# Moving 103 of 150 weight rests, and two modulation rests, from VectorE to GpSimd

## The chip, the cores and the metric

One core of a Trainium2 chip runs the whole program. A time is device microseconds of one execution; lower is better. The kernel before took 1244.33 us, the median of three runs (1243.83 to 1247.04).

## The reference

Two transformer-like blocks run on 256 tokens of 1024 values in fp32. The first has an HGRN2 mixer and an RG-LRU mixer side by side and a gated feed-forward part with 2816 inner columns. The second has a modulation vector from `c`, retention and stick-breaking attention, and PEER: 8 heads choose 16 of 16384 experts for each token, and the rows of the chosen experts are gathered.

```python
h = h + jnp.einsum('bse,ed->bsd', mixed, w_out[l])
hn = rms_norm(h, ffn_norm_w[l])
gate, up = jnp.split(jnp.einsum('bsd,df->bsf', hn, w_gate_up[l]), 2, axis=-1)
h = h + jnp.einsum('bsf,fd->bsd', jax.nn.silu(gate) * up, w_down[l])
...
mod = jax.nn.silu(c) @ ada_w[layer] + ada_b[layer]      # 6 x 1024 values
...
u = expert_down[ib]                                     # gathered rows
a = jnp.einsum('pd,ped->pe', xb, u)
```

## The kernel before

The input lies transposed in SBUF: eight tiles of 128 features by 256 tokens. A weight matrix is cut in **units** of 128 x 1024 values (512 KB). The sync engine loads them in program order into a ring of 16 slots, `ring_sb`; a unit waits until the one 16 places before it is no longer needed.

TensorE computes in a reduced fp32 format (`F32R`), so each weight and each input is split in two. ScalarE copies a unit to that format, into one of six slots of `whi` (L852, "hi"). The **rest**, the unit minus its hi, is computed on VectorE into `ring_lo` (L1285). A product is then three matmuls for each 128 x 128 piece: hi by the input's hi (L403), hi by the input's rest (L406), and the weight's rest by the input's hi (L431, L432, L420, L608, L620). So TensorE needs a unit's hi first and its rest last. `HI`, `LOV` and `USED` are the semaphores' counters: hi made, rest made, unit used up.

Every engine has its order written out by hand. The same list of `groups` (pairs of units, mostly) tells ScalarE and VectorE which units to split at each `take`: six units may be held, so splitting runs some six units ahead of TensorE. The units that are split, `SPLIT`, are 150: numbers 0 to 31 for the first mixers, 32 to 97 for the feed-forward part (44 gate and up, 22 down), 98 to 133 for the second block, 134 to 149 for PEER's queries.

The stages, by the time at which they run: the first norm and HGRN2 and LRU projections until about 130 us, with a chain of chunk states (`state_step`, L1467) beside them; the output product and the second norm until 150; the feed-forward part until 344; sums and norm of the second block until 370; attention until 500; output product, norm and the first queries until 553; and from then on the **gather part**: GpSimd issues 256 gathers of rows (L1886), VectorE takes a dot product with each (L1834), TensorE adds up the second halves (L819, L822).

The feed-forward part is a loop over j: gate and up of j, then down of j - 2. VectorE multiplies there (L1584, L1586) and makes the rest of the result (`alo`, L1588). In the same loop VectorE sums the modulation: 48 units of `ada` each scaled by a value of silu(c) and added to `accm` (L1564, L1567: `ada_part`). When one of the six parts c = 0 to 5 of `accm` is complete, ScalarE makes its hi (L1032) and VectorE its rest (L1576); TensorE later sums them over the partitions (`ada_sums`, L634, L635). Parts 4 and 5 are complete last, at the end of the loop. In front of the down products of the last two units TensorE waits for both units' rests at once.

GpSimd has nothing to do before the first gather. Its arithmetic cannot be seen in this kernel.

## Time and profile before

| | |
|---|---|
| median of the runs | 1244.33 us |
| profiled execution, own time | 1247.04 us |
| its span | 1245.2 us |
| TensorE busy | 84% |
| VectorE busy | 71% |
| ScalarE busy | 36% |
| GpSimd busy | 23% |
| mean granted TensorE clock | 0.925 |

The span is the part of the execution between the first and the last instruction of the trace; the durations below all come from this one execution. A busy TensorE is not one at its peak, since matmuls are pipelined: how many of them begin in a stretch says more. The granted clock is 1.00 at 2.4 GHz and 0.50 at 1.2 GHz. What ended an engine's idle time stands in brackets in the timeline.

### The profile page before, as it was taken

Reading aid. Unit: us, or ns where it says so; the run is one execution under the profiler, and the core shown is the slowest. Engines: PE = TensorE matmul, PEld = TensorE weight load, DVE = VectorE, ACT = ScalarE, POOL = GpSimd, SP = SyncE. Lnnn points to the kernel's source line nnn. Section 1 sums busy time; section 2 is a strip of 40 time slices with the busy share of each in tenths; the row PEclk is TensorE's granted clock in tenths of the full one; section 3 lists DMA queues with packets and bytes.
Section 4 is the critical chain, followed back from the end, with each engine's and each line's share of the span. In section 5 each row is a group of like instructions: output and inputs, shape, how many; then the busy total and the mean of one; then the engine's idle time right before and its main releaser. Section 6 shows DMA issues by size and latency. Waiting matters only on the chain.

```text
span 1245.2 us, 14506 instructions
## 1 busy us (share of the span) xinstructions
PE 1045.2 (84%) x5192; PEld 737.9 (59%) x5192; DVE 885.6 (71%) x1820; ACT 443.0 (36%) x840; POOL 291.3 (23%) x260
## 2 busy tenths in 40 slices
PE   6999999999989999978789666976778667966887
PEld 6988999999988776877464232332333223422333
DVE  6977689897784773677656776677766776677453
ACT  5635554543446544544322222222212221222110
POOL 0000000000000000011345344533454445533630
PEclk9998999999979999989899788987898889987999
DMA  9432469898824322129599999999999999999993
GB/s 358 171 145 77 136 249 363 330 331 311 286 92 170 118 85 94 42 93 396 209 381 424 421 422 421 421 422 421 420 423 422 421 421 421 421 422 422 420 422 137
DMA packets 67751, 378.59 MB, mean 304 GB/s; under 512 B 7520, under 2 KB 7776, under 8 KB 34912
## 3 DMA queue, kind: packets, MB, share of 16 engines
q0 software_dynamic: 36864, 268.45, 52.1%
q1 hardware_dynamic: 29952, 107.12, 23.7%
q10 hardware_dynamic: 864, 2.10, 0.5%
q8 instruction: 42, 0.69, 0.2%
q14 instruction: 29, 0.24, 0.0%
HBM read 376.59 MB, written 1.05 MB: 303 GB/s over the span
## 4 chain that ended last, share of the span: by engine, by line
PE 43%; DMA 23%; DVE 22%; issue 6%; ACT 5%; POOL 1%; SPq 0%; ACTq 0%; DVEq 0%; POOLq 0%
DMA ring_sb<-in_peer,idsb 10%; PE pb L819 8%; PE pb L822 7%; DMA x_rows<-in_peer,idsb 7%; PE pb L403 7%; PE pb L406 7%; DMA whi_rows<-in_peer,idsb 4%; PE pb L431 4%; DVE ring_lo L1285 4%; ACT whi L852 1%; PE pb L608 1%; DMA arena<-in_peer,idsb 1%; DVE arena L1776 1%; DVE arena L1771 1%; DVE arena L1774 1%
## 5 line engine op out<-in xcount | busy, mean ns | idle before, releaser
L1886 POOL DMA_INDIRECT ring_sb<-in_peer,idsb x140 | 158.5, 1132 | 754.3 <-DVE idsb L1816 553.1
L403 PE MATMUL pb<-xhi,whi 128*128 128x256 f32 x928 | 242.3, 294 | 8.5 <-ACT arena L1224 6.4
L1834 DVE CUSTOM_DVE_ANT_0 ring_sb<-ring_sb,arena 128x1024 f32<-128x1024 f32 x140 | 169.7, 1225 | 96.7 <-DMA ring_sb<-in_peer,idsb 96.7
L406 PE MATMUL pb<-xlo,whi 128*128 128x256 f32 x928 | 235.0, 287 | 0.7 <-DVE xlo L1746 0.3
L819 PE MATMUL pb<-ring_sb,arena 128*128 128x512 f32 x280 | 154.3, 634 | 66.1 <-ACT arena L1239 66.1
L1285 DVE TENSOR_TENSOR ring_lo<-ring_sb,whi 128x1024 fp32r<-128x1024 f32 x150 | 175.8, 1221 | 43.2 <-ACT whi L852 43.2
L403 PEld LDWEIGHTS pb<-xhi,whi 128*128 128x128 f32 x928 | 180.3, 194 | 14.4 <-ACT arena L1224 6.7
L406 PEld LDWEIGHTS pb<-xlo,whi 128*128 128x128 f32 x928 | 180.3, 194 | 5.3 <-issue 3.3
L852 ACT ACTIVATE whi<-ring_sb 128x1024 fp32r<-128x1024 f32 x150 | 149.3, 1047 | 11.6 <-DMA ring_sb<-in_w_down 5.3
L822 PE MATMUL pb<-ring_sb,arena 128*128 128x512 f32 x280 | 149.1, 615 | 0.0
L1232 ACT ACTIVATE arena<-arena 128x4 f32<-128x4 f32 x64 | 13.1, 205 | 375.0 <-DVE arena L1834 375.0
L819 PEld LDWEIGHTS pb<-ring_sb,arena 128*128 128x128 f32 x280 | 55.5, 203 | 137.4 <-issue 137.4
L1239 ACT ACTIVATE arena<-cs,arena 128x128 f32<-128x128 f32 x256 | 81.8, 390 | 50.4 <-DVE arena L1841 47.5
L822 PEld LDWEIGHTS pb<-ring_sb,arena 128*128 128x128 f32 x280 | 56.0, 200 | 73.3 <-issue 73.3
L431 PE MATMUL pb<-xhi,ring_lo 128*128 128x256 f32 x644 | 93.6, 286 | 1.3 <-DVE ring_lo L1285 1.3
L431 PEld LDWEIGHTS pb<-xhi,ring_lo 128*128 128x128 f32 x644 | 85.0, 194 | 1.6 <-DVE ring_lo L1285 1.6
L819 PE MATMUL pb<-whi_rows,arena 128*128 128x512 f32 x96 | 54.1, 647 | 35.7 <-ACT arena L1239 35.7
L1834 DVE CUSTOM_DVE_ANT_0 whi_rows<-whi_rows,arena 128x1024 f32<-128x1024 f32 x48 | 58.3, 1227 | 36.1 <-DMA whi_rows<-in_peer,idsb 35.3
L1886 POOL DMA_INDIRECT whi_rows<-in_peer,idsb x48 | 54.6, 1137 | 67.0 <-PE pb L822 61.1
L819 PEld LDWEIGHTS pb<-whi_rows,arena 128*128 128x128 f32 x96 | 19.4, 208 | 62.1 <-issue 62.1
L819 PE MATMUL pb<-x_rows,arena 128*128 128x512 f32 x64 | 35.0, 629 | 24.3 <-ACT arena L1239 24.3
L1834 DVE CUSTOM_DVE_ANT_0 x_rows<-x_rows,arena 128x1024 f32<-128x1024 f32 x32 | 38.9, 1227 | 21.4 <-DMA x_rows<-in_peer,idsb 21.3
(320 smaller groups left out, 1748.1 us busy)
## 6 DMA issues: line engine op xcount, KB each, us to landing
ring_sb<-in_ada SPq DMA_DIRECT2D x48, 512.0 KB, 5.3
ring_sb<-in_w_gu SPq DMA_DIRECT2D x44, 512.0 KB, 6.8
ring_sb<-in_w_in SPq DMA_DIRECT2D x40, 512.0 KB, 5.6
ring_sb<-in_w_down SPq DMA_DIRECT2D x22, 512.0 KB, 5.6
ring_sb<-in_w_out SPq DMA_DIRECT2D x16, 512.0 KB, 3.5
ring_sb<-in_w_q SPq DMA_DIRECT2D x16, 512.0 KB, 4.6
ring_sb<-in_peer,idsb POOLq DMA_INDIRECT x140, 20.2
ring_sb<-in_w_iv SPq DMA_DIRECT2D x4, 512.0 KB, 15.5
```

The source lines that it names most:

```text
L403: e.matmul(o, hi_w(u)[:, c], xh(k), start=start, stop=False, skip_group_check=skip)
L406: e.matmul(o, hi_w(u)[:, c], xl(k), start=False, stop=False, skip_group_check=skip)
L431: e.matmul(o, lo_w(u)[:, kc(k)], hi_of(k), start=False, stop=False)
L608: mm = e.matmul(o, lo_w(u)[:, kc(n)], ah_of(k), start=False, stop=False, skip_group_check=True)
L819: mm = e.matmul(pb[4 + 2 * tile][:, :], dgr[col % 16], o[:, 1024:1536], start=begin, stop=end)
L822: e.matmul(pb[5 + 2 * tile][:, :], dgr[col % 16], o[:, 1536:2048], start=begin, stop=end).then_inc(*PU.up(("row", col)))
L852: e.activation(hi_w(u), slot(u), ACT.Copy).then_inc(*HI.up(u))
L1232: e.activation(ae[:, i * R:i * R + R], aa[:, i * R:i * R + R], ACT.Gelu).then_inc(*AD.up(("gelu", i)))
L1239: e.activation(dgr[col % 16], c_("ident"), ACT.Copy, scale=ae[:, col:col + 1]).then_inc(*AD.up(("dg", col)))
L1285: e.tensor_tensor(lo_w(u), slot(u), hi_w(u).bitcast(F32), SUB).then_inc(*LOV.up(u))
L1834: e.tensor_tensor_reduce(o, o, h2t[tile], 1.0, 0.0, MUL, ADD, aa[:, col:col + 1]).then_inc(*VD.up(("dot", i, j) if j < R - 1 else ("dot", i)))
L1886: e.indirect_dma_start(rows_at[s], None, peer, bass.IndirectOffsetOnAxis(ap=idsb[:, col:col + 1], axis=0)).then_inc(s_row[s], 16)
```

## The change

Three of four rests (by a unit's place in `SPLIT`) are computed on GpSimd instead of VectorE, except those of the query weights, which all stay on VectorE, and those of the three groups that follow the feed-forward part, which all go to GpSimd. The rests of modulation parts 4 and 5 go to GpSimd too. A unit's rest is then announced by `LOG` or by `LOV`, and who needs it waits for the one that applies. VectorE waits once, ahead of the attention part, for GpSimd's two modulation rests.

```diff
+        g_att = len(groups)
         U_sq = pairs([unit(w_in2[16 + i]) for i in range(4)])
...
+        on_pool = {u: i % 4 != 3 and u not in U_wq for i, u in enumerate(SPLIT)}
+        on_pool |= {u: True for g in groups[g_att:g_att + 3] for u in g}
...
         def rest_of(u):
-            return LOV.at(u)
+            return (LOG if on_pool[u] else LOV).at(u)
...
-                    e.wait_ge(*VM.at(("lo", n)))
+                    e.wait_ge(*(VM if n < 4 else GM).at(("lo", n)))
...
             def split(new):
                 for u in new:
-                    e.wait_ge(*HI.at(u))
-                    e.tensor_tensor(lo_w(u), slot(u), hi_w(u).bitcast(F32), SUB).then_inc(*LOV.up(u))
+                    if not on_pool[u]:
+                        e.wait_ge(*HI.at(u))
+                        e.tensor_tensor(lo_w(u), slot(u), hi_w(u).bitcast(F32), SUB).then_inc(*LOV.up(u))
...
             e.wait_ge(*VR.at("cos"))
+            for c in range(4, 6):
+                e.wait_ge(*GM.at(("lo", c)))
             take(U_sq[0:2])
...
         def pool(e):
+            def rests(us):
+                for u in us:
+                    if on_pool[u]:
+                        e.wait_ge(*HI.at(u))
+                        e.tensor_tensor(lo_w(u), slot(u), hi_w(u).bitcast(F32), SUB).then_inc(*LOG.up(u))
+
+            def ada_rest(c):
+                e.wait_ge(*AM.at(("hi", c)))
+                e.tensor_tensor(accl[:, c * 1024:(c + 1) * 1024], accm[:, c * 1024:(c + 1) * 1024],
+                                acch[:, c * 1024:(c + 1) * 1024].bitcast(F32), SUB).then_inc(*GM.up(("lo", c)))
+
+            rests(SPLIT[:nsplit[U_dn[NF - 2]]])
+            for c in (4, 5):
+                ada_rest(c)
+            rests(SPLIT[nsplit[U_dn[NF - 2]]:])
```

GpSimd's instructions from its start, before: it goes straight to the gathers, whose rows land in the ring and in two spare places.

```order
L1907 UNCONDITIONAL_BRANCH [waits barrier_Pool_Activation_PE_DVE_SP_gather]
L1886 DMA ring_sb<-in_peer,idsb 128x2048 [waits s_unit_used,s_dve_ids]
L1886 DMA ring_sb<-in_peer,idsb 128x2048 [waits s_unit_used] x3
L1886 DMA arena<-in_peer,idsb 128x2048 [waits s_x_rest]
L1886 DMA xn<-in_peer,idsb 128x2048 [waits s_act_query]
L1886 DMA ring_sb<-in_peer,idsb 128x2048 [waits s_pe_rows] x4
```

And after the change (the lines of the code are up to 23 higher there; `s_hi_split` is the semaphore that counts `HI`):

```order
L1930 UNCONDITIONAL_BRANCH [waits barrier_Pool_Activation_PE_DVE_SP_gather]
L1886 ISA
L1886 TENSOR_TENSOR ring_lo<-ring_sb,whi 128x1024 [waits s_hi_split] x72
L1890 TENSOR_TENSOR more_lo<-arena,more_lo 128x1024 [waits s_act_mod] x2
L1886 TENSOR_TENSOR ring_lo<-ring_sb,whi 128x1024 [waits s_hi_split] x31
L1909 DMA ring_sb<-in_peer,idsb 128x2048 [waits s_unit_used,s_dve_ids]
L1909 DMA ring_sb<-in_peer,idsb 128x2048 [waits s_unit_used] x3
```

All rests stand ahead of the gathers: 72 of units, the two of the modulation (`more_lo`), and 31 more, of which the first two are those of the last down units.

On VectorE, the last two passes of the feed-forward loop and the first sums behind it, before:

```order
L1588 TENSOR_TENSOR alo<-arena,ahi 128x256
L1567 SCALAR_TENSOR_TENSOR arena<-ring_sb,small,arena 128x1024 x2
L1285 TENSOR_TENSOR ring_lo<-ring_sb,whi 128x1024 x2
L1584 TENSOR_TENSOR arena<-pb,arena 128x256
L1586 TENSOR_TENSOR arena<-arena,pb 128x256
L1588 TENSOR_TENSOR alo<-arena,ahi 128x256
L1576 TENSOR_TENSOR more_lo<-arena,more_lo 128x1024
L1567 SCALAR_TENSOR_TENSOR arena<-ring_sb,small,arena 128x1024
L1285 TENSOR_TENSOR ring_lo<-ring_sb,whi 128x1024 x2
L1576 TENSOR_TENSOR more_lo<-arena,more_lo 128x1024 x2
L1600 TENSOR_TENSOR hT<-hT,pb 128x256 x2
L1306 TENSOR_SCALAR sq<-sq,small 128x256
```

The same stretch after the change:

```order
L1593 TENSOR_TENSOR alo<-arena,ahi 128x256
L1571 SCALAR_TENSOR_TENSOR arena<-ring_sb,small,arena 128x1024 x2
L1589 TENSOR_TENSOR arena<-pb,arena 128x256
L1591 TENSOR_TENSOR arena<-arena,pb 128x256
L1593 TENSOR_TENSOR alo<-arena,ahi 128x256
L1581 TENSOR_TENSOR more_lo<-arena,more_lo 128x1024
L1571 SCALAR_TENSOR_TENSOR arena<-ring_sb,small,arena 128x1024
L1605 TENSOR_TENSOR hT<-hT,pb 128x256 x2
L1310 TENSOR_SCALAR sq<-sq,small 128x256
```

Four rests of units and two of the modulation have gone from this stretch; the sums of `hT` follow the last modulation step directly.

On TensorE, where the last down products begin (`ahi` and `alo` are the feed-forward result and its rest), before:

```order
L406 MATMUL pb<-alo,whi 128x256
L608 MATMUL pb<-ahi,ring_lo 128x256
L403 MATMUL pb<-ahi,whi 128x256 [waits s_hi_split,s_rest_split,s_glu_rest,s_glu_hi]
L406 MATMUL pb<-alo,whi 128x256
L620 MATMUL pb<-ahi,ring_lo 128x256
L403 MATMUL pb<-ahi,whi 128x256
```

And after the change:

```order
L409 MATMUL pb<-alo,whi 128x256
L611 MATMUL pb<-ahi,ring_lo 128x256
L406 MATMUL pb<-ahi,whi 128x256 [waits s_hi_split,s_rest_gpsimd,s_glu_rest,s_glu_hi]
L409 MATMUL pb<-alo,whi 128x256
L623 MATMUL pb<-ahi,ring_lo 128x256
L406 MATMUL pb<-ahi,whi 128x256
```

The products are the same in the same order; the wait in front of them is now for GpSimd's counter.

## Rows read from the trace of the kernel before

**Rows 1.** Page, first section: busy time of each engine.

```profile
PE 1045.2 (84%) x5192; PEld 737.9 (59%) x5192; DVE 885.6 (71%) x1820; ACT 443.0 (36%) x840; POOL 291.3 (23%) x260
```

**Rows 2.** Busy time by stretch: us, then busy (count) by engine, clock, DMA share, GB/s.

```profile
210.00:240.00 30.00, 30.00 (x252) 30.00 (x252) 27.41 (x33) 15.16 (x20) 0.00 (x0) 1.00 0.92 338
```

**Rows 3.** Groups by line: names, shapes, count | busy us, mean ns | idle before, releaser.

```profile
L1285 DVE TENSOR_TENSOR ring_lo<-ring_sb,whi 128x1024 fp32r<-128x1024 f32 x150 | 175.8, 1221 | 43.2 <-ACT whi L852 43.2
L852 ACT ACTIVATE whi<-ring_sb 128x1024 fp32r<-128x1024 f32 x150 | 149.3, 1047 | 11.6 <-DMA ring_sb<-in_w_down 5.3 <-DMA ring_sb<-in_w_in 2.7 <-PE pb L608 1.7
L1567 DVE SCALAR_TENSOR_TENSOR arena<-ring_sb,small,arena 128x1024 f32<-128x1024 f32 x42 | 51.9, 1280 | 0.0
L1564 DVE TENSOR_SCALAR arena<-ring_sb,small 128x1024 f32<-128x1024 f32 x6 | 4.2, 748 | 0.0
L1588 DVE TENSOR_TENSOR alo<-arena,ahi 128x256 fp32r<-128x256 f32 x22 | 9.4, 425 | 10.6 <-ACT ahi L1046 10.6
```

**Rows 4.** Timeline of VectorE and GpSimd in the gather part; L1834's min/median/max ns.

```profile
678.62 1.23 DVE L1834 CUSTOM_DVE_ANT_0 xn<-xn,arena 128x1024 f32<-128x1024 f32 x1 [0.81 <-DMA xn<-in_peer,idsb]
683.58 1.23 DVE L1834 CUSTOM_DVE_ANT_0 ring_sb<-ring_sb,arena 128x1024 f32<-128x1024 f32 x1 [1.25 <-DMA ring_sb<-in_peer,idsb]
678.47 0.94 POOL L1886 DMA_INDIRECT x_rows<-in_peer,idsb  x1 [0.30 <-issue]
683.66 1.96 POOL L1886 DMA_INDIRECT ring_sb<-in_peer,idsb  x1 [0.52 <-issue]
L1834 DVE CUSTOM_DVE_ANT_0 x_rows<-x_rows,arena x32: 1219/1224/1299, 662.7 to 1230.0; 128x1024 f32<-128x1024 f32 x32
```

**Rows 5.** Timeline of VectorE and TensorE at the start: start us, us, what.

```profile
14.82 0.48 DVE L1322 SCALAR_TENSOR_TENSOR xn<-hT,vv,rstd 128x256 f32<-128x256 f32 x1
16.49 0.28 PE L420 MATMUL pb<-xhi,ring_lo 128*128 128x256 f32 x1
```

**Rows 6.** Timeline of TensorE and VectorE at two waits of the mixers.

```profile
52.28 1.09 PE L515 MATMUL pb<-cs,arena 128*128 128x128 f32 x8 [1.26 <-DVE arena L1435]
105.17 2.35 DVE L1285 TENSOR_TENSOR ring_lo<-ring_sb,whi 128x1024 fp32r<-128x1024 f32 x2
108.61 1.73 PE L554 MATMUL pb<-arena 128*128 128x32 f32 x8 [2.54 <-DVE arena L1467]
```

**Rows 7.** Timeline of the three engines around the feed-forward part.

```profile
147.46 0.67 PE L461 MATMUL pb<-sq,cs 128*128 128x256 f32 x2 [1.51 <-DVE sq L1303]
161.70 2.36 DVE L1285 TENSOR_TENSOR ring_lo<-ring_sb,whi 128x1024 fp32r<-128x1024 f32 x2 [1.62 <-ACT whi L852]
175.35 0.86 PE L431 MATMUL pb<-xhi,ring_lo 128*128 128x256 f32 x5 [1.35 <-DVE ring_lo L1285]
331.05 2.35 DVE L1285 TENSOR_TENSOR ring_lo<-ring_sb,whi 128x1024 fp32r<-128x1024 f32 x2
338.09 0.28 PE L620 MATMUL pb<-ahi,ring_lo 128*128 128x256 f32 x1
339.67 1.99 ACT L1032 ACTIVATE more_lo<-arena 128x1024 fp32r<-128x1024 f32 x2
352.55 2.05 PE L461 MATMUL pb<-sq,cs 128*128 128x512 f32 x2 [3.47 <-DVE sq L1309]
354.39 1.91 PE L465 MATMUL pb<-sq,cs 128*128 128x512 f32 x2
```

**Rows 8.** Busy time by stretch, where TensorE's clock matters.

```profile
108.60:115.40 6.80, 6.79 (x32) 6.79 (x33) 3.85 (x7) 0.00 (x0) 0.00 (x0) 0.52 0.03 10
343.60:349.00 5.40, 5.40 (x50) 5.34 (x48) 5.25 (x14) 2.00 (x5) 0.00 (x0) 1.00 0.68 250
355.30:366.20 10.90, 10.90 (x50) 10.38 (x49) 9.47 (x19) 6.61 (x13) 0.00 (x0) 0.50 0.06 24
366.20:372.90 6.70, 6.70 (x50) 6.70 (x50) 5.17 (x15) 1.02 (x2) 0.00 (x0) 0.85 0.00 0
```

**Rows 9.** Timeline of TensorE at the third norm's sums.

```profile
530.66 0.67 PE L461 MATMUL pb<-sq,cs 128*128 128x256 f32 x2 [2.90 <-DVE sq L1303]
```

More of the change, by code:

```diff
@@ L202, in build @@
         s_row = [sem(f"s_row{i}") for i in range(15)]
-        HI, LOV, USED = (Steps(sem(n)) for n in ("s_hi_split", "s_rest_split", "s_unit_used"))
+        HI, LOG, LOV, USED = (Steps(sem(n)) for n in ("s_hi_split", "s_rest_gpsimd", "s_rest_vector", "s_unit_used"))
         XHI, XLO, GHI, GLO = (Steps(sem(n)) for n in ("s_x_hi", "s_x_rest", "s_glu_hi", "s_glu_rest"))
@@ L212, in build @@
         PG, AG, VG = (Steps(sem(n)) for n in ("s_pe_ffn", "s_act_ffn", "s_dve_ffn"))
-        PM, AM, VM = (Steps(sem(n)) for n in ("s_pe_mod", "s_act_mod", "s_dve_mod"))
+        PM, AM, VM, GM = (Steps(sem(n)) for n in ("s_pe_mod", "s_act_mod", "s_dve_mod", "s_pool_mod"))
         PS, AS, VS = (Steps(sem(n)) for n in ("s_pe_sb", "s_act_sb", "s_dve_sb"))
@@ L1118, in act @@
                     for c in range(6):
-                        e.wait_ge(*VM.at(("lo", c)))
+                        e.wait_ge(*(VM if c < 4 else GM).at(("lo", c)))
                 e.activation(half(sbq, i), pb[where["sq", i]][:, :], ACT.Copy).then_inc(*AS.up(("sq", i)))
@@ L1573, in ada_split @@
                     c = late.pop(0)
-                    o = accm[:, c * 1024:(c + 1) * 1024]
-                    e.wait_ge(*AM.at(("hi", c)))
-                    e.tensor_tensor(accl[:, c * 1024:(c + 1) * 1024], o, acch[:, c * 1024:(c + 1) * 1024].bitcast(F32),
-                                    SUB).then_inc(*VM.up(("lo", c)))
+                    if c < 4:
+                        o = accm[:, c * 1024:(c + 1) * 1024]
+                        e.wait_ge(*AM.at(("hi", c)))
+                        e.tensor_tensor(accl[:, c * 1024:(c + 1) * 1024], o, acch[:, c * 1024:(c + 1) * 1024].bitcast(F32),
+                                        SUB).then_inc(*VM.up(("lo", c)))
             for j in range(NF + 2):
```

3 lines of the change are left out of this document (2 added, 1 removed).

## The prediction

> **What bounds the kernel now.** I read the page's first section, the stages, the groups of instructions, and last the stretches where TensorE sat idle. TensorE is busy for 84% of the span, VectorE for 71%, GpSimd for 23% [rows 1], and GpSimd's share lies wholly in the last part: the rests are all on VectorE, 150 of them at 1.221 us, and each follows ScalarE's copy of 1.047 us [rows 3]. So the question is what TensorE waits for until the gather part. In the feed-forward part the answer is nothing: 252 matmuls in each 30 us at a granted clock of 1.00, in the stretch 210 to 240 us as in the others from 180 to 330 [rows 2], which is 119 ns each. A pass of that part (gate, up, down: 72 matmuls) takes 8.6 us, and a faster VectorE gives nothing there. Elsewhere TensorE waits for VectorE now and then: 1.26 us at 52.28, 2.54 at 108.61, 1.51 at 147.46, 1.35 at 175.35, 3.47 at 352.55, 2.90 at 530.66 [rows 6, 7, 9]. Together 13 us, 1% of the span: that, and a little clock, is all that a relieved VectorE can bring. From the first gather on nothing is changed; that part moves as one piece.
>
> **The price of a rest on GpSimd.** The trace has no arithmetic on GpSimd. From below: VectorE's 1.22 us for the same operation. From above: an engine that must fetch its two operands one after the other takes two passes, 2 x 1.047 = 2.09 by ScalarE's pace or 2 x 1.221 = 2.44 by VectorE's [rows 3]. I take 2.3, between the last two. The Trainium skill (GPSIMD Engine Reference, "3.1 Elementwise — side-by-side cycle accounting") has 4497 ns for a two-input operation of 2048 elements and lays it to one read port; by it a rest would be an estimated 2.25 us, which changes no step.
>
> **Whether it runs beside VectorE.** This decides the sign. The two engines meet in the gather part [rows 4]. GpSimd's descriptor instruction takes 0.94 us when it starts before VectorE's dot product (678.47 against 678.62). When it starts 0.08 us after one (683.66 against 683.58), it takes 1.96: it stood still until the dot product, which reads two SBUF operands, was through (684.81). The other way, the dot product, 1.224 us at the median, grows to 1.299 at most, since GpSimd reads only its few indices. So the two exclude each other for as long as one reads, and the later one waits for the whole of the earlier. A rest on GpSimd reads for about its whole 2.3 us. I therefore take it that every VectorE instruction with two SBUF operands, and the scaling of a whole tile too, waits for a running GpSimd rest, and the reverse; those with one operand in PSUM do not. The Trainium skill (SBUF — State Buffer, "Who interferes with whom") says the same of VectorE instructions with two SBUF inputs against a GpSimd instruction that reads SBUF: whoever starts first has the shared pair for the whole instruction. By that rule, the trace agrees with 1.96 against 0.94 us. Without it the sum is that of rival 1.
>
> **The change part by part.** Of the 150 rests 103 go to GpSimd (the 16 of the query weights stay, as does each fourth, but all six of the three groups after the feed-forward part go), and two of the six modulation rests. VectorE sheds 105 x 1.22 = 128 us of work and GpSimd takes on 105 x 2.3 = 242 us, in the order of the units.
>
> 1. Start. The first rest runs from 12.2 on GpSimd to 14.5. VectorE starts the norm at 14.82 [rows 5], by then GpSimd's second rest, ready at once, is at work or slips in behind one norm step, until 17.2. TensorE's first product with a rest went at 16.49, it goes near 18.5: +2.0.
> 2. To 52 us. VectorE has two dozen operations on four columns each here (L1401 to L1412), at 0.2 us in a chain. Each GpSimd rest that meets them holds the next for up to 2.3. Before that, one such wait delays the four-column inputs for ScalarE's exponentials, and ScalarE's copy of units 6 and 7 stands behind these; against it stand the rests that leave, four of 1.2 us in the chain ahead of the scan. Four rests fall in there: 4 x 2.3 - 4 x 1.2 = +4.4, and I take +4, between 0 (they miss the chain) and +7. In particular the 1.26 us wait at 52.28 does not go.
> 3. 52 to 160 us. The pair of rests at 105.17, 2.27 us, stands in front of the state step (L1467) whose end lets TensorE go on at 108.61 [rows 6]. They leave VectorE, but the first of them is now ready on GpSimd while the scan before them runs, takes the read side at 104.0, and the product after the scan (1.2 us) waits 2.3 for it: the state step comes as late as before. 0, between -4.6 (nothing in the way: 2.2 us, and 24 matmuls at 0.12 instead of 0.22 us, since the clock fell behind this wait, another 2.4) and +2.
> 4. Feed-forward part. The rests of it run from 161.70 [rows 7] until the last down products begin at 338.09: 176.4 us. In this time the two engines need the shared read side for 45 rests on GpSimd (103.5 us), 15 on VectorE (18.3), 42 modulation steps at 1.28 and 6 at 0.75 (58.3), 22 `alo` rests at 0.425 (9.4) and four modulation rests like the others (4.9) [rows 3]. Sum 194.4, 18.0 more than there is. TensorE waits for it, as the rests come last: +18. At 1.22 us a rest the sum is 146 and nothing is late; at 2.09 it is +8.5, at 2.44 +24.
> 5. End of that part. Before, the rests of the last two down units were done at 331.05 + 2.3 us, long before their use. Now they stand on GpSimd behind modulation rests 4 and 5, whose inputs ScalarE gives at 340.7 and 341.7 [rows 7]. Four rests from 340.7: 340.7 + 4 x 2.3 = 349.9, and TensorE stands from 338.1 to there, 11.8 us. (With 1.22 each: until 345.6; with 2.44: 350.5.) Then the clock is low, as it was in 355.3 to 366.2 (0.50) after 3.47 us of waiting [rows 7, 8]; behind the wait at 108.61 it took until 115.4 to come back. I take 6 us: 28 matmuls x 0.10 = 2.8 more (50 in 10.9 us [rows 8] are 0.218 each, against 0.119). TensorE then has its 48 down products (5.7), modulation sums (5.3), norm sums (352.55 to 356.3 before, at the low clock, so 1.9 at the high one), and the other modulation sums (5.3 instead of 10.9, as no idle time is left to lower the clock). 349.9 + 2.8 + 5.7 + 5.3 + 1.9 + 5.3 = 370.9. The 3.47 us at 352.55 are gone, for VectorE does without two pairs of rests ahead of its sums. But the four rests of the next units now meet VectorE's small steps and the norm: it starts at 371.6, and after eight norm steps, an estimated 0.8 each, and the last products the first pair ends near 378.9, against 372.9 before: +6. Bounds: -0.6 at 1.22 us a rest, +11 if the clock stays low through the first modulation sums.
> 6. Attention: where before two rests of 1.2 stood in line on VectorE, now 1.5 of 2.3 may block the pair: 0 (-1 to +5).
> 7. Third norm: only the pair 132, 133 leaves; the four rests behind it, of query weights, stay and set the wait at 530.66 [rows 9]. 0 (-1.8 to 0).
>
> Sum: 2 + 4 + 0 + 18 + 6 + 0 + 0 = +30. The profiled execution took 1247.04 us (span 1245.2), so 1277.0 there; on the median of the runs, 1244.33, it is 1274.3.
>
> **Rivals.**
> 1. The engines do not hold each other up: the index read may be a special case, since there is no GpSimd arithmetic in the trace. Then step 1 and 4 are 0, the waits at 52.28 (-1.3), 108.61 with its clock (-4.6), 147.46 (-1.5), most of 175.35 (-1.2) and 1.8 of 530.66 go, and at the feed-forward end the stall without the norm's delay leaves 376.6 against 372.9, +3.7. Sum -6.7: 1237.6, faster. For it: every rest on the page is far ahead of its use in the feed-forward part. Against it: the 1.96 us.
> 2. GpSimd's rest is short, 1.2 to 1.5 us, or the exclusion holds for less than the instruction. Step 4 is 0, step 5 about 0, steps 1 and 2 cost +2, gains of 3: about 1243, no change. Nothing in the trace speaks for the short rest.
> 3. The slower side: the stalls of step 4 come in pieces long enough to bring the clock down, as 2.54 us at 108.61 did. A pass at 0.50 takes 72 x 0.218 = 15.7 us instead of 9.5; in four of 20 passes that is +25 on top: 1299. It decides from one wait of 2.5 us on. Against it: spread over 20 passes the 18 us are 0.9 each.
>
> **How the numbers follow.** Forecast 0.68, rival 1 0.12, rival 2 0.10, rival 3 0.10. The forecast's own range is 1252 to 1292 (step 4 at 8.5 and 24, step 5 at 0 and 11, step 2 at 0 and 7). For 8 in 10 I leave out rival 1 and some of rival 3: 1246 to 1298. Under 0.3% (3.7 us) a measurement tells nothing from no change. Faster: rival 1 and a little of 2, 0.14. Within: half of rival 2, 0.05. Slower: the rest, 0.81.
>
> **What would show it.** On GpSimd rests of 2.1 to 2.5 us alone and longer ones where VectorE is at work; on VectorE modulation steps (1.28 in rows 3) whose mean grows by a microsecond; TensorE under 252 matmuls in 30 us in the feed-forward part; then about 12 us of TensorE idle ahead of the last down products, released by GpSimd; the gather part as long as before. I am wrong if VectorE's two-operand instructions keep their 1.22 and 1.28 us (rival 1), or if rests on GpSimd take well under 2 us.

## The result: 1307.28 us, 5.0% slower

The changed kernel took 1307.28 us in the median of four runs (1304.16 to 1308.26). The runs of the kernel before beside them have a median of 1244.08 (1242.96 to 1247.04), and the ratio is 1.0501, with a 95% interval of 1.0480 to 1.0521. Forecast were 1274.3 us and a range of 1246 to 1298. The sign was right. The loss is 63 us and not 30, and 1307.28 us lies outside the range.

Columns as in [rows 1, 3]: first the engines' busy time, from the page of the changed kernel.

```profile
PE 1058.2 (81%) x5192; PEld 747.9 (57%) x5192; DVE 914.7 (70%) x1715; ACT 442.3 (34%) x840; POOL 579.4 (44%) x365
```

Then the groups by line that answer to VectorE's four, and the new one of GpSimd.

```profile
L1886 POOL TENSOR_TENSOR ring_lo<-ring_sb,whi 128x1024 fp32r<-128x1024 f32 x103 | 281.0, 2752 | 285.6 <-ACT whi L855 285.6
...
L1289 DVE TENSOR_TENSOR ring_lo<-ring_sb,whi 128x1024 fp32r<-128x1024 f32 x47 | 93.5, 2002 | 27.9 <-ACT whi L855 27.9
...
L1571 DVE SCALAR_TENSOR_TENSOR arena<-ring_sb,small,arena 128x1024 f32<-128x1024 f32 x42 | 101.2, 2451 | 0.0
...
L1568 DVE TENSOR_SCALAR arena<-ring_sb,small 128x1024 f32<-128x1024 f32 x6 | 12.7, 2164 | 0.0
...
L1593 DVE TENSOR_TENSOR alo<-arena,ahi 128x256 fp32r<-128x256 f32 x22 | 15.6, 711 | 10.6 <-ACT ahi L1049 10.6
```

VectorE has shed 103 unit rests and is busier than before, 914.7 us for 885.6. The rests that it kept take 2.00 us at the mean instead of 1.221, the modulation steps (now L1571) 2.45 instead of 1.280, the scalings 2.16 instead of 0.748, and `alo` 0.71 instead of 0.425. None of these instructions was changed. TensorE too is busy for longer, 1058.2 us for 1045.2, with the same 5192 matmuls: its mean granted clock is 0.914, for 0.925 before. The extremes of VectorE's and GpSimd's instructions say how the two meet (count: shortest/median/longest in ns):

```profile
L1571 DVE SCALAR_TENSOR_TENSOR arena<-ring_sb,small,arena x42: 1271/3395/3440, 193.2 to 385.7; 128x1024 f32<-128x1024 f32 x42
...
L1591 DVE TENSOR_TENSOR arena<-arena,pb x22: 420/421/423, 184.0 to 382.7; 128x256 f32<-128x256 f32 x22
...
L1886 POOL TENSOR_TENSOR ring_lo<-ring_sb,whi x103: 2334/2570/3400, 12.2 to 579.3; 128x1024 fp32r<-128x1024 f32 x103
```

A rest alone on GpSimd takes 2.33 to 2.42 us. Half of the modulation steps take about 3.4 us, which is their own 1.28 and most of a rest. L1591, which stands between them in the same loop and reads one operand from PSUM, keeps its 0.42 us all 22 times.

How late each milestone comes, from the start times of the same instruction in both traces:

| milestone | before | after | late by | added |
|---|---|---|---|---|
| products behind the scan (L515, now L518) | 52.28 | 61.03 | 8.8 | 8.8 |
| sums of the second norm | 147.46 | 167.20 | 19.7 | 11.0 |
| first down product with a rest (L608, now L611) | 169.3 | 190.8 | 21.5 | 1.8 |
| the last of these | 337.7 | 383.1 | 45.4 | 23.9 |
| first product behind the norm with `xlo` | 366.56 | 421.06 | 54.5 | 9.1 |
| sums of the third norm | 530.66 | 590.92 | 60.3 | 5.8 |
| end of the span | 1245.2 | 1305.4 | 60.2 | -0.1 |

The gather part moved as one piece. All of the loss lies ahead of it, where GpSimd does the rests. TensorE's longer waits outside the feed-forward part, which answer to [rows 6, 7, 9]:

```profile
61.03 1.97 PE L518 MATMUL pb<-cs,arena 128*128 128x128 f32 x8 [7.39 <-DVE arena L1439]
64.43 3.46 PE L526 MATMUL pb<-arena 128*128 128x128 f32 x16 [1.43 <-DVE arena L1441]
...
79.50 0.47 PE L451 MATMUL pb<-whi,xhi 128*128 128x512 f32 x1 [3.40 <-DVE ring_lo L1289]
...
125.07 1.58 PE L557 MATMUL pb<-arena 128*128 128x32 f32 x8 [2.30 <-DVE arena L1471]
...
167.20 1.19 PE L464 MATMUL pb<-sq,cs 128*128 128x256 f32 x2 [3.34 <-DVE sq L1307]
...
397.06 0.55 PE L406 MATMUL pb<-ahi,whi 128*128 128x256 f32 x1 [13.64 <-POOL ring_lo L1886]
...
421.06 0.58 PE L409 MATMUL pb<-xlo,whi 128*128 128x256 f32 x1 [3.31 <-DVE xlo L1321]
```

Six of the seven name VectorE as the one that let TensorE go on, and one GpSimd (397.06, the two rests behind the modulation rests). In the feed-forward part, from 190.8 to 383.1 us, TensorE waits longest for rests that VectorE makes (us in total, times, longest):

```profile
PE pb L434 <- DVE ring_lo L1289: 14.2, 5, 4.1
```

For GpSimd's rests it waits 13.64 us at 397.06, and 0.2 us in all other places together. Elsewhere GpSimd's rests make VectorE late, and VectorE TensorE.

### The profile page after: what moved, and what is told of

It reads as the page before. It is cut to its first block, busy times and chain, and to the rows that moved or that the text cites. A ratio compares the mean times of both kernels' runs of the same rounds, so it can differ in the third digit from the quotient of the medians.

```text
span 1305.4 us, 14509 instructions
## 1 busy us (share of the span) xinstructions
PE 1058.2 (81%) x5192; PEld 747.9 (57%) x5192; DVE 914.7 (70%) x1715; ACT 442.3 (34%) x840; POOL 579.4 (44%) x365
## 4 chain that ended last, share of the span: by engine, by line
DVE 35%; PE 28%; DMA 21%; issue 7%; ACT 6%; POOL 3%; SPq 0%; ACTq 0%; DVEq 0%; POOLq 0%
DMA ring_sb<-in_peer,idsb 9%; DVE arena L1571 8%; PE pb L822 7%; DMA x_rows<-in_peer,idsb 7%; PE pb L825 6%; DVE ring_lo L1289 4%; DMA whi_rows<-in_peer,idsb 4%; PE pb L406 3%; PE pb L409 3%; ACT whi L855 2%; PE pb L434 2%; DMA arena<-in_peer,idsb 1%; POOL ring_sb L1909 1%; DVE arena L1783 1%; DVE xn L1326 1%
## 5 line engine op out<-in xcount | busy, mean ns | idle before, releaser
L1886 POOL TENSOR_TENSOR ring_lo<-ring_sb,whi 128x1024 fp32r<-128x1024 f32 x103 | 281.0, 2752 | 285.6 <-ACT whi L855 285.6
L406 PE MATMUL pb<-xhi,whi 128*128 128x256 f32 x928 | 246.4, 298 | 10.7 <-ACT arena L1227 6.9
L409 PE MATMUL pb<-xlo,whi 128*128 128x256 f32 x928 | 239.7, 291 | 6.0 <-DVE xlo L1321 3.3
L406 PEld LDWEIGHTS pb<-xhi,whi 128*128 128x128 f32 x928 | 183.7, 198 | 16.9 <-ACT arena L1227 7.1
L409 PEld LDWEIGHTS pb<-xlo,whi 128*128 128x128 f32 x928 | 183.8, 198 | 10.9 <-DVE xlo L1321 3.8
L1289 DVE TENSOR_TENSOR ring_lo<-ring_sb,whi 128x1024 fp32r<-128x1024 f32 x47 | 93.5, 2002 | 27.9 <-ACT whi L855 27.9
L1571 DVE SCALAR_TENSOR_TENSOR arena<-ring_sb,small,arena 128x1024 f32<-128x1024 f32 x42 | 101.2, 2451 | 0.0
L406 PE MATMUL pb<-ahi,whi 128*128 128x256 f32 x176 | 52.0, 295 | 17.4 <-POOL ring_lo L1886 13.6
```

Of the source, the lines that this page charges most:

```text
L406: e.matmul(o, hi_w(u)[:, c], xh(k), start=start, stop=False, skip_group_check=skip)
L409: e.matmul(o, hi_w(u)[:, c], xl(k), start=False, stop=False, skip_group_check=skip)
L1289: e.tensor_tensor(lo_w(u), slot(u), hi_w(u).bitcast(F32), SUB).then_inc(*LOV.up(u))
L1571: e.scalar_tensor_tensor(out=o, in0=slot(u), scalar=cs8[:, k:k + 1], in1=o, op0=MUL, op1=ADD).then_inc(*VM.up(("ada", n)))
L1886: e.tensor_tensor(lo_w(u), slot(u), hi_w(u).bitcast(F32), SUB).then_inc(*LOG.up(u))
```

## What happens where the two meet

Timeline of GpSimd and VectorE in the changed kernel behind the scan, where most of the second and third milestones' lateness begins:

```profile
60.55 15.96 POOL L1886 TENSOR_TENSOR ring_lo<-ring_sb,whi 128x1024 fp32r<-128x1024 f32 x6 [15.17 <-ACT whi L855]
...
60.90 3.39 DVE L1441 TENSOR_TENSOR arena<-arena 128x1024 f32<-128x1024 f32 x1
64.21 2.46 DVE L1446 TENSOR_SCALAR xn<-xn,vv 128x256 f32<-128x256 f32 x1
66.70 7.56 DVE L1450 SCALAR_TENSOR_TENSOR xn<-xn,vv 128x255 f32<-128x255 f32 x3
74.19 2.48 DVE L1446 TENSOR_SCALAR xn<-xn,vv 128x256 f32<-128x256 f32 x1
76.70 1.52 DVE L1450 SCALAR_TENSOR_TENSOR xn<-xn,vv 128x255 f32<-128x255 f32 x3
```

GpSimd has six rests in a row, from 60.55 to 76.51. In these 16 us VectorE gets six instructions done: a product (3.39 instead of 1.22), a scaling of 256 columns (2.46 instead of 0.41), three steps of the convolution (7.56 for three, 2.5 each instead of 0.5), another scaling (2.48). Each is let in when a rest ends. As soon as the rests are through, the same three steps take 1.52 together (76.70). So beside a row of rests a short instruction of VectorE takes as long as a rest, 2.5 us for 0.4 or 0.5.

## Experiments

All times are against the kernel before, run on the same chip beside them. The first ones split the change or move a part of it; then the disputed cost is measured by itself, and the dose is varied.

**Only the first mixers' rests on GpSimd**

```diff
-        on_pool = {u: i % 4 != 3 and u not in U_wq for i, u in enumerate(SPLIT)}
-        on_pool |= {u: True for g in groups[g_att:g_att + 3] for u in g}
+        on_pool = {u: i % 4 != 3 and i < 32 for i, u in enumerate(SPLIT)}
```

(Here, and in every kernel below that leaves only some rests of the mixers or of the feed-forward part on GpSimd, modulation rests 4 and 5 are back on VectorE. Where a diff shows one new line for `on_pool` alone, it replaces the same two lines.)

> Only the rests of the first mixers go to GpSimd (24 of the units 0 to 31); the feed-forward part, attention and the modulation rests stay on VectorE. Lock theory: each VectorE instruction with only SBUF operands that meets a GpSimd rest (2.36 us) waits for its end, and the loss of this part, 22.5 us in the changed kernel (TensorE's products at 158.6 us came at 180.8), stays and is handed on: 1244 + 22 = 1266 us, ratio 1.018. Rival, lateness: TensorE waits for rests that a slower engine hands over late, and nothing else; then nearly nothing of this part remains, since only 0.3 us of TensorE's waiting there is for GpSimd: 1244 to 1249.

Measured: 1264.73 us, ratio 1.0162 (1.0133 to 1.0191), +21. The second norm's sums begin at 167.08 and those of the next one at 373.31, 20.8 behind the 352.55 of [rows 7]: what these 24 rests cost is never given back. Lateness, the rival, falls.

**Only rests of the feed-forward part on GpSimd**

```diff
+        on_pool = {u: i % 4 != 3 and 32 <= i < 96 for i, u in enumerate(SPLIT)}
```

> Only rests of the feed-forward part go to GpSimd (48 of units 32 to 95); units 96 and 97, which the last down products wait for, the modulation rests and all others stay on VectorE. Lock theory: the part takes 23 us longer as in the changed kernel, and the 13.6 us wait in front of the last down products is gone: 1267 us, ratio 1.018. Rival, compounding: the loss there comes from a ring and splitting that were already late when the part began; then it is under 10 us here, since the part begins on time.

Measured: 1275.28 us, ratio 1.0255 (1.0221 to 1.0289), +32 where 23 were expected. Between the first and the last down product (168.6 to 361.7) the part takes 193.1 us, against 168.4 before and 192.3 in the changed kernel. So it loses the same 24 us when it begins on time, and compounding falls. More is lost behind it: TensorE waits 3.06 us in front of the last down products, on VectorE's `alo`, and 2.51 us at 389.81 behind the norm, where it did not wait before. The two parts make 21 + 32 = 53 of the 63 us; the other 10 belong to the rests that neither kernel moves, at the end of the loop and behind it.

**GpSimd's order at the end of the loop**

```diff
-            rests(SPLIT[:nsplit[U_dn[NF - 2]]])
+            rests(SPLIT[:nsplit[U_dn[NF - 1]] + 1])
             for c in (4, 5):
                 ada_rest(c)
-            rests(SPLIT[nsplit[U_dn[NF - 2]]:])
+            rests(SPLIT[nsplit[U_dn[NF - 1]] + 1:])
```

> As the changed kernel, but GpSimd does the rests of units 96 and 97 ahead of the two modulation rests instead of behind them. Queue theory: they are ready before the last down products begin, the 13.6 us wait of TensorE goes, and the clock does not fall behind it: 1307 - 13 = 1294 us, ratio to the kernel before 1.040. Rival: the rests are late because ScalarE's hi of these units is late, or because the modulation sums then wait instead: under 5 us are won, 1302 or more.

Measured: 1302.80 us, ratio 1.0481 (1.0448 to 1.0514): 4.5 us won against the changed kernel, and not 13. The intervals of the two ratios overlap, so the gain rests on the two traces as well (spans of 1301.3 and 1305.4 us). It is as small as the rival said, for a cause that the rival did not name. Its trace (TensorE, then VectorE):

```profile
387.42 0.55 PE L406 MATMUL pb<-ahi,whi 128*128 128x256 f32 x1 [3.75 <-DVE alo L1593]
...
404.80 2.05 PE L464 MATMUL pb<-sq,cs 128*128 128x512 f32 x2 [4.64 <-DVE sq L1313]
...
392.68 2.29 DVE L1307 TENSOR_TENSOR sq<-sq 128x256 f32<-128x256 f32 x1
394.89 2.59 DVE L1313 SCALAR_TENSOR_TENSOR sq<-sq,small 128x256 f32<-128x256 f32 x1
```

The last down products begin at 387.42 instead of 397.06, 9.6 us earlier, as the wait of 13.64 has shrunk to 3.75. But then GpSimd's next four instructions, the two modulation rests and two rests of units, 389.9 to 399.7, lie beside VectorE's sums for the norm (L1307, L1313: 2.3 to 2.6 us instead of 0.42 and 0.48), TensorE waits 4.64 for them at 404.80, and at the third norm's sums (586.65 for 590.92) 4.3 us are left of the 9.6. In the changed kernel the second norm's sums come after the rests, since TensorE's long wait had put them off: one delay had covered the other.

**The same without the rests that meet the norm**: order as above, and the six units 98 to 103 on VectorE.

```diff
-        on_pool = {u: i % 4 != 3 and u not in U_wq for i, u in enumerate(SPLIT)}
-        on_pool |= {u: True for g in groups[g_att:g_att + 3] for u in g}
+        on_pool = {u: i % 4 != 3 and u not in U_wq and not 98 <= i < 104 for i, u in enumerate(SPLIT)}
```

> As the kernel with GpSimd's order changed (1302.8 us), and the six rests behind the feed-forward part (units 98 to 103) back on VectorE. That kernel began the last down products 9.6 us earlier than the changed one, but only 4.2 us of it were left at the end of attention, as its rests then met the sums and steps of the second norm (L1307, L1313, L1326, L1321, each held 1.2 to 2.1 us). If this is where it went: 5 to 7 us come back, 1297 us. If VectorE's own rests delay the norm as much: no change, 1303.

Measured: 1297.62 us, ratio 1.0438 (1.0404 to 1.0471), 5.2 us below the last. The wait for the norm's sums is 2.78 us instead of 4.64, the one behind the norm 1.11 instead of 3.15. These two are 3.9 us of what the kernel before this one had lost again. The second modulation rest still lies beside the start of the sums.

**Each GpSimd rest in four pieces**

```diff
-                        e.tensor_tensor(lo_w(u), slot(u), hi_w(u).bitcast(F32), SUB).then_inc(*LOG.up(u))
+                        for p in range(4):
+                            op = e.tensor_tensor(lo_w(u)[:, p * 256:(p + 1) * 256], slot(u)[:, p * 256:(p + 1) * 256],
+                                                 hi_w(u)[:, p * 256:(p + 1) * 256].bitcast(F32), SUB)
+                        op.then_inc(*LOG.up(u))
```

> As the changed kernel, but each GpSimd rest of a unit is four instructions of 256 columns. Lock theory: a waiting VectorE instruction is let in after a piece of some 0.6 us instead of 2.36, so the chain of short operations of the mixers loses 5 to 8 us instead of 22; in the feed-forward part the sum of both engines' work stays, and with it its 23 us, and the 13.6 us wait stays: 1307 - 15 = 1292 us. Rival, GpSimd is only slow and late: four instructions for one change nothing or add their overhead, 1307 to 1315. Rival, all of the loss is the waiting time of single instructions: feed-forward loss falls too, 1275.

Measured: 1279.39 us, ratio 1.0280 (1.0250 to 1.0309): 28 us won with nothing moved and more instructions on the slower engine. That lies between the 1292 us expected and the 1275 of the rival that lays all of the loss to single waits. Shortest, median and longest of a modulation step and of a piece:

```profile
L1571 DVE SCALAR_TENSOR_TENSOR arena<-ring_sb,small,arena x42: 1279/1757/1765, 177.7 to 364.0; 128x1024 f32<-128x1024 f32 x42
...
L1887 POOL TENSOR_TENSOR ring_lo<-ring_sb,whi x412: 717/742/1773, 12.6 to 558.4; 128x256 fp32r<-128x256 f32 x138
...
L611 PE MATMUL pb<-ahi,ring_lo x160: 278/283/420, 180.4 to 362.7; 128*128 128x256 f32 x160
```

Four pieces alone are 4 x 0.717 = 2.87 us of GpSimd, half a microsecond more than one rest, but a modulation step now waits for one piece: 1.76 us at the median instead of 3.40. The first down product comes 11 us late instead of 21.5, the feed-forward part takes 182.3 us, 14 more than before instead of 24. The wait in front of the last down products stays (13.21). So most of the trouble outside that wait is not that a rest is late or slow, but how long VectorE is shut out at a time.

The next two measure the disputed cost: all rests on VectorE, and on GpSimd work that no one waits for.

**Reads for nobody**

```diff
         def pool(e):
+            e.wait_ge(s_cst, 16)
+            done = 0
+            for i, u in enumerate(SPLIT[:32]):
+                if i % 4 != 3:
+                    e.wait_ge(*HI.at(u))
+                    if done:
+                        e.wait_ge(s_dum, done)
+                    done += 1
+                    e.tensor_tensor(subk_sb[:, 0:896], cs[:, 0:896], cs[:, 0:896], SUB).then_inc(s_dum, 1)
```

(`subk_sb` is unused at that time; ScalarE waits for all 24 ahead of the feed-forward part, and no such wait shows in the trace: the last is done at 167.3 us.)

> The kernel before, with all rests on VectorE, and on GpSimd 24 subtractions of 128x896 constants (read from SBUF, result used by nobody) that start when ScalarE's hi of the units 0 to 31 (three of four) is made, as the mixers' rests did. Lock theory: VectorE's chain is held as in the kernel with the mixers' rests on GpSimd, which lost 21 us, although nothing waits for GpSimd now; a little less since each lasts 2.1 instead of 2.36 us, a little more since VectorE keeps its 24 rests: 1244 + 20 = 1264 us. Lateness theory (the loss is that of results handed over late): 1244 us, no change.

Measured: 1278.57 us, ratio 1.0284 (1.0258 to 1.0309), +35 where 20 were expected. With results that nobody needs the loss is larger than with the 24 rests moved (+21). Lateness of GpSimd's results cannot be the cause here. That the loss is larger is probably because VectorE still has its own 24 rests; no run separates this.

**Writes for nobody**: the same with

```diff
-                    e.tensor_tensor(subk_sb[:, 0:896], cs[:, 0:896], cs[:, 0:896], SUB).then_inc(s_dum, 1)
+                    e.memset(subk_sb[:, :], 0.0).then_inc(s_dum, 1)
```

> The same 24 places, but a GpSimd instruction that only writes: memset of 128x2048. If what excludes VectorE is GpSimd's reading of SBUF: no change, 1244 us, and memsets that overlap VectorE's two-operand instructions at full speed. If any access of GpSimd to SBUF excludes: as much loss per microsecond of memset as in the reading kernel, 1255 to 1270 us by how long a memset takes.

Measured: 1252.61 us, ratio 1.0062 (1.0041 to 1.0083), +9. The rests of VectorE and the GpSimd instructions (shortest/median/longest), first with the reads:

```profile
L1287 DVE TENSOR_TENSOR ring_lo<-ring_sb,whi x150: 1209/1220/2737, 12.0 to 645.5; 128x1024 fp32r<-128x1024 f32 x150
...
L1885 POOL TENSOR_TENSOR subk_sb<-cs x24: 1681/2477/2741, 12.0 to 165.6; 128x896 f32<-128x896 f32 x24
```

The same two with the writes:

```profile
L1287 DVE TENSOR_TENSOR ring_lo<-ring_sb,whi x150: 1212/1219/1227, 12.2 to 620.6; 128x1024 fp32r<-128x1024 f32 x150
...
L1885 POOL MEMSET subk_sb<- x24: 1805/1812/1927, 12.2 to 141.1; 128x2048 f32 x24
```

With reads VectorE's rests take up to 2.74 us, with writes none of 150 is above 1.227, and some of them lie wholly beside a memset. So VectorE's instruction with two SBUF operands waits for GpSimd's reads and not for its writes. What is held by the memsets is another kind, the scaling with one SBUF operand. In the kernel before:

```profile
L1391 DVE TENSOR_SCALAR arena<-arena,small x4: 407/408/414, 29.2 to 32.8; 128x256 f32<-128x256 f32 x4
```

Beside the memsets:

```profile
L1393 DVE TENSOR_SCALAR arena<-arena,small x4: 407/1215/2082, 31.1 to 36.4; 128x256 f32<-128x256 f32 x4
```

And one scaling of four columns there, from the timeline:

```profile
38.31 1.88 DVE L1403 TENSOR_SCALAR small<-small 128x4 f32<-128x4 f32 x1
```

Two of its four are held for a memset, up to 2.08 us for 0.41, and so is L1403, 1.88 us for four columns. TensorE's products behind the scan come at 59.22 instead of 52.28, and nothing more is lost after them: the end of the trace is 5.6 us late. The Trainium skill (SBUF — State Buffer, "Who interferes with whom") has both halves: a VectorE instruction with two SBUF inputs contends with a GpSimd instruction that reads SBUF and not with one that only writes it, while `tensor_scalar` can enter a mode that takes both ports and contends with GpSimd. These two kernels agree, with 1.227 against 2.08 us.

**How the loss grows with the share**: one of four, and all of the feed-forward rests (units 32 to 95) on GpSimd.

```diff
+        on_pool = {u: i % 4 == 0 and 32 <= i < 96 for i, u in enumerate(SPLIT)}   # one of four
+        on_pool = {u: 32 <= i < 96 for i, u in enumerate(SPLIT)}                  # all
```

> One of four rests of the feed-forward part on GpSimd (16 of units 32 to 95) instead of three of four (which cost 25 us between the first and the last down product), all else on VectorE. Capacity theory, the one of my prediction: VectorE's and GpSimd's work with SBUF is 16 x 2.36 + 44 x 1.22 + 73 = 164 us, below the 176 there are: the part takes its 168.4 us, 1244 in all. Holding theory: each meeting costs by itself, a third of the loss stays, some 8 us: 1252.

> All 64 rests of the units 32 to 95 on GpSimd, none on VectorE, all else on VectorE. Capacity theory: in a pass of the feed-forward part the two engines need the shared side for 3 x 2.36 + 2.4 x 1.28 + 0.43 = 10.6 us, and TensorE 8.6, so over some 20 passes the part becomes 41 us longer (24.7 with three of four, 3.8 with one of four): 1244 + 43 = 1287 us. Queue theory (TensorE waited for VectorE's rests because they stand behind held modulation steps in its queue, which no longer happens when VectorE has no rests): less than the 24.7 us, 1262.

Measured: 1250.18 us (1.0052, 1.0033 to 1.0070) with 16 rests, 1270.45 us (1.0206, 1.0173 to 1.0238) with all 64, and, from above, 1275.28 with 48. The first and last down product (last two numbers of a row) and what TensorE waited for in front of its products with rests (us, times). With 16 rests:

```profile
L610 PE MATMUL pb<-ahi,ring_lo x160: 281/283/283, 169.6 to 341.8; 128*128 128x256 f32 x160
...
  DVE ring_lo L1288: 3.5, 1
```

With 48:

```profile
L610 PE MATMUL pb<-ahi,ring_lo x160: 278/283/420, 168.6 to 361.7; 128*128 128x256 f32 x160
...
  DVE ring_lo L1288: 13.4, 5
```

With all 64:

```profile
L610 PE MATMUL pb<-ahi,ring_lo x160: 278/283/419, 168.7 to 357.8; 128*128 128x256 f32 x160
...
  POOL ring_lo L1883: 1.8, 4
```

The part takes 172.2, 193.1 and 189.1 us, for 168.4 before. It is not the share alone: with 64 rests it is shorter than with 48. What TensorE does between the first and the last down product, with the same 1391 or 1392 matmuls each time:

| rests on GpSimd | us | TensorE idle | TensorE busy | mean granted clock |
|---|---|---|---|---|
| none (before) | 168.4 | 1.4 | 167.1 | 1.00 |
| 16 | 172.2 | 3.6 | 168.6 | 0.99 |
| 48 | 193.1 | 16.8 | 176.3 | 0.95 |
| 64 | 189.1 | 14.1 | 175.0 | 0.98 |
| 42 within these bounds (changed kernel) | 192.3 | 18.5 | 173.8 | 0.97 |

With 48, TensorE waits 13.4 us in five places for a rest on VectorE (1.3 in one place in the kernel before), up to 4.1 us at a time. A rest on VectorE stands in its queue behind modulation steps that are held 3.4 us each, though it is urgent and they are not. That is 12 of the 24.7 us. Another 9.3 us are matmuls that take longer: by the mean clock, an estimated 0.05 x 193.1 = 9.7 us.

With 64 there is no such rest, and TensorE waits 1.8 us for GpSimd's. But it waits 9.4 us in 13 places for ScalarE's hi, most of it in front of the down products (from 180 to 355 us):

```profile
L405 PE MATMUL pb<-ahi,whi 128*128 128x256 f32 x145 | 43.5, 300 | 11.1 <-ACT whi L854 8.2 <-issue 2.8
```

ScalarE in turn waits there for weights of `w_down` to land, 24.7 us (5.3 before), and the sync engine that issues them waits 134.2 us for VectorE's modulation steps to free a slot of the ring (93.4 before). So the held modulation steps reach TensorE on a second path, through the ring.

With 16 the 3.8 us lie between the two theories, 0 and 8, and 2.2 of them are one wait for a rest on VectorE, at 177.74. With 64, the 1270.45 us lie between the queue theory (1262) and the capacity theory (1287): 10.6 us a pass were expected, and 8.6 + 20.7 / 20 passes are about 9.6. Where both queues are full a modulation step and a rest take turns every 3.35 us (the step's median in the all-GpSimd kernel is 3.42, a rest's 3.35), and 1.28 + 2.36 would be 3.64: a handover gives back some 0.3 us. No run keeps 48 rests on GpSimd and changes VectorE's order alone, so how the waits with 48 divide between too much work and the order of the queue is not shown.

**The six rests behind the scan**

```diff
+        on_pool = {u: i % 4 != 3 and (i < 12 or 20 <= i < 32) for i, u in enumerate(SPLIT)}
```

> As the kernel with only the mixers' rests on GpSimd (24 rests, 1264.7 us, +21), but the six that it ran in a row from 60.6 to 76.5 us of the changed kernel (three of four of the units 12 to 19) are back on VectorE. There each of VectorE's short operations (L1446, L1450, 0.42 and 0.5 us) waited for a rest of its own, and TensorE, which was 8.8 us late at 52.3, was 16.7 late at 78. If those six are the cause of that step: the state steps come 8 to 9 us earlier, 1256 us. If the loss is only put off, because other rests then meet the chain: 1263 or more.

Measured: 1258.82 us, ratio 1.0112 (1.0080 to 1.0144), 5.9 us below the 24 of the first kernel. The convolution's scalings and steps are whole again:

```profile
L1445 DVE TENSOR_SCALAR xn<-xn,vv x4: 407/408/408, 64.4 to 72.3; 128x256 f32<-128x256 f32 x4
...
L1449 DVE SCALAR_TENSOR_TENSOR xn<-xn,vv x12: 482/484/486, 64.9 to 73.8; 128x255 f32<-128x255 f32 x4, 128x254 f32<-128x254 f32 x4, 128x253 f32<-128x253 f32 x4
```

TensorE's products with the states begin at 91.9 instead of 98.4 us, 6.5 us earlier where 8 to 9 were expected. So 6 to 7 us of the first kernel's 21 came from these six, and they are not made up or lost again later: its first down product comes at 182.5 instead of 189.4. Some 9 are the start until 52 us, as in the changed kernel, and the rest is spread.

**VectorE's order, nothing on GpSimd.** The waits of [rows 6, 7, 9] that were to go can be had from VectorE's own queue:

```diff
-                take(U_g[2 * i:2 * i + 2])
                 if i == 0:
                     state_step(5)
+                take(U_g[2 * i:2 * i + 2])
...
-                    if i == 3:
-                        split(la.take(us[3]))
+                    late = la.take(us[3]) if i == 3 else []
...
                             part(nm, k - 1)
+                    split(late)
```

> The kernel before with nothing on GpSimd: only VectorE's order is changed. The pair of rests in front of the state step (L1467, the wait of 2.54 us at 108.61) stands behind it, and in the two residual sums the last pair of rests stands behind the last two sums (waits of 1.51 us at 147.46 and 2.90 at 530.66). If VectorE's queue is what those waits were for: 2.3 us and the low clock behind it (2.4) at the first, 1.5 and 1.8 at the others, -4 to -8 us, 1238. If the rests, now later, are waited for instead: within 0.3%, 1243 to 1247.

Measured: 1237.73 us, ratio 0.9964 (0.9942 to 0.9987). TensorE's waits at the state step and the third norm:

```profile
105.44 1.08 PE L554 MATMUL pb<-arena 128*128 128x32 f32 x8 [0.28 <-DVE arena L1467]
...
519.22 0.67 PE L461 MATMUL pb<-sq,cs 128*128 128x256 f32 x2 [0.76 <-DVE sq L1303]
```

They were 2.54 and 2.90 us; that of the second norm is gone. One more pair of rests behind the scan:

```diff
-                take(U_qq[2 * i:2 * i + 2])
+                new = la.take(U_qq[2 * i:2 * i + 2])
+                la.used(2)
+                if i == 0:
+                    split(new)
...
             e.tensor_tensor_scan(bb, sq[:, 0:1024], lf, 0.0, MUL, ADD).then_inc(*VH.up("bb"))
+            split(new)
```

> The kernel with VectorE's order changed and nothing on GpSimd (1237.7 us, 0.9964 of the kernel before), and one more pair of rests, the one at 41.26 us, moved behind the scan (L1428). The scan and the products behind it come 2.3 us earlier, which is worth the 1.26 us for which TensorE waits at 52.28, no more: 1236.5, ratio 0.995. Rival: TensorE then waits for the rests instead, 1238 or more.

Measured: 1236.49 us, ratio 0.9949 (0.9931 to 0.9967); the wait of 1.26 us at 52.28 is 0.28:

```profile
51.67 1.09 PE L515 MATMUL pb<-cs,arena 128*128 128x128 f32 x8 [0.28 <-DVE arena L1439]
```

The last step cannot be told from the one before it by time alone, but both beat the kernel before, the second by 7 us. It has the lowest median of all versions here.

## Why the prediction was wrong, step by step

**What bounds the kernel, and the price.** Right: a rest alone on GpSimd takes 2.33 to 2.42 us, where 2.3 was taken from a range of 1.22 to 2.44. The estimate by the Trainium skill (GPSIMD Engine Reference, "3.1 Elementwise — side-by-side cycle accounting"), 2.25 us, is some 5% below. Before the change TensorE did not wait for VectorE in most of the feed-forward part, and VectorE was not relieved at all.

**Whether the engines run beside each other.** Right in kind: the later one waits for the whole of the earlier, both ways. This decided the sign, and rivals 1 and 2 fall with it. That four pieces give back 28 us shows that it is the whole instruction that counts.

**Step 1 and 2, to 52 us: +6 forecast, 8.8 measured.** The right mechanism, at the upper end of its bounds (0 to 7, and the 2 of the start). The price was set at "four rests, less four of 1.2 that leave". In the trace the four rests from 34.80 to 45.38 hold a rest, both L1395 and L1405 in turn.

**Step 3, 52 to 160 us: 0 forecast (-4.6 to +2), 11.0 measured to the second norm and 1.8 to the first down product.** This is the step that failed: it put this stretch at nothing. It looked at one place, the pair of rests in front of the wait at 108.61, and there it was right: a wait of 2.30 us is left at 125.07. It did not ask what GpSimd would do at all the other places, as if only places where TensorE already waited could matter. VectorE was 92% and 82% busy there (third number of a row), in a chain on which TensorE's next products hang, and the six rests at 60.55 fall on its shortest instructions. Priced as step 2 was (six instructions held for a rest of 2.36 each, less the six of 1.22 that leave: 14.2 - 7.3), this place would have been +7, and the kernel without these six says 6 to 7. Of the 12.8 us of step 3 some 5 are matmuls at a lower clock: TensorE is busy 92.2 us for 89.6 up to the second norm and 23.6 for 21.3 behind it, with the same number of matmuls.

The two stretches in the kernel before:

```profile
30.00:60.00 30.00, 28.61 (x221) 27.40 (x220) 27.70 (x53) 20.52 (x26) 0.00 (x0) 1.00 0.54 193
60.00:90.00 30.00, 29.19 (x197) 26.20 (x196) 24.52 (x43) 12.79 (x19) 0.00 (x0) 1.00 0.38 141
```

**Step 4, the feed-forward part: +18 forecast (8.5 to 24), 23.9 measured.** The size was just within its bounds, the cause half right. The sum of 194.4 us counts the work for the shared side; it does not say where TensorE stands still, or that it slows. From the first to the last down product, before and in the changed kernel:

```profile
169.30:337.70 168.40, 167.05 (x1391) 166.84 (x1390) 146.85 (x168) 76.03 (x104) 0.00 (x0) 1.00 0.91 331
190.80:383.10 192.30, 173.77 (x1391) 171.67 (x1390) 180.85 (x126) 73.83 (x102) 128.04 (x42) 0.97 0.79 283
```

TensorE is idle for 17.2 us more and busy for 6.7 us more with the same 1391 matmuls. Of the idle time 14.2 us are the five waits for rests that VectorE makes, behind held modulation steps in its queue, of which the sum knows nothing; with all rests on GpSimd they vanish. Nor does it know of the some 0.3 us that each handover gives back, or of the path through the ring. For 64 rests the same sum, with the measured 2.36, gave +41, twice the 20.7 that came: the nearness of 18 and 23.9 is partly luck.

Rival 3 (the clock) was right in kind and too large. The prediction held against it that the 18 us, spread over 20 passes, are 0.9 each. They came in pieces of up to 4.1 us, and the mean clock is 0.97: an estimated 0.03 x 192.3 = 5.8 us, where the rival had 25. One stretch, with 216 matmuls for the 252 of [rows 2]:

```profile
210.00:240.00 30.00, 27.65 (x216) 27.26 (x215) 28.45 (x20) 10.94 (x15) 21.16 (x8) 0.94 0.84 306
```

**Step 5, the end of that part: +6 forecast (-0.6 to +11), 9.1 measured**, from the last down product to the first product behind the norm. The wait was forecast at 11.8 us and was 13.64; the low clock behind it was seen too, though not for how long:

```profile
397.00:405.00 8.00, 7.94 (x48) 7.97 (x49) 4.00 (x11) 1.65 (x5) 4.37 (x2) 0.69 0.00 0
```

What was short is the norm. Its sums were taken to be free, and most of them were; but its steps, put at an estimated 0.8 us each, met the next four rests:

```profile
410.99 9.73 POOL L1886 TENSOR_TENSOR ring_lo<-ring_sb,whi 128x1024 fp32r<-128x1024 f32 x4 [9.62 <-ACT whi L855]
...
414.72 3.80 DVE L1326 SCALAR_TENSOR_TENSOR xn<-hT,small,rstd 128x256 f32<-128x256 f32 x2 [1.53 <-ACT rstd L1069]
418.44 2.56 DVE L1321 SCALAR_TENSOR_TENSOR xlo<-xn,small,xhi 128x256 fp32r<-128x256 f32 x1
```

Three steps of 0.48 us took 6.4 together, and TensorE waited 3.31 for them at 421.06.

**Steps 6 and 7, attention and third norm: 0 forecast (-2.8 to +5), 5.8 measured** from the first product behind the norm to the third norm's sums. Only 1.4 us of that are more idle time of TensorE. For 4.3 us it is busy longer, 159.4 us for 155.1, with the same 972 matmuls, at a mean clock of 0.97 for 0.99. What lowered the clock there was not looked into.

The sum of what was short: 2.8 + 12.8 + 5.9 + 3.1 + 5.8 = 30.4 us, against 60.2 - 30. Two fifths are step 3. What the misses have in common: outside the feed-forward part I priced meetings mainly where the profile before had a wait, and nowhere but in step 5 a lower clock. The new waits and the slower matmuls have one sign, so they could not average out. All upper bounds of the steps together (2 + 7 + 2 + 24 + 11 + 5 + 0 = 51) would give 1295 us, which is below what was measured: the range, made of the priced steps alone, was too narrow above. Its inner ends, 1252 and 1292, do not follow from the three terms named with them either; these give 1255 and 1288.

One caution on the single traces: behind the sums of the modulation (L634) TensorE's clock stays low for a different time from kernel to kernel. These sums last 22.2 us in the kernel before (343.6 to 365.8), and 17.9 in the one with VectorE's new order (338.4 to 356.3), with the same wait of 3.47 us in them. Milestones behind them carry up to 4 us of that, and the medians of the runs do not have to agree with one trace to the microsecond. Why the clock came back sooner in some was not settled.

## What to carry to other kernels

Moving SBUF-to-SBUF arithmetic from VectorE to an idle GpSimd did not relieve VectorE here: where the two met, an instruction of VectorE with both operands in SBUF, or a scaling within SBUF, however short, waited for up to a whole GpSimd instruction, 0.4 us turned into 2.5. Before such a move, walk VectorE's queue through all stages and not only past the waits that the profile shows now, and count for each stretch how many GpSimd instructions will lie in it; add the matmuls that a lower clock behind each new wait will slow. If it must be, keep the GpSimd instructions short, keep urgent ones out of a queue behind held ones, and look first at the order of VectorE's own queue, which here gave 7 us where the move cost 63.
